# A hybrid attention layer on eight cores: another order of the four programs in the code, and a later wait for the last stores

## The edit

Role 0's program moves from the innermost branch, where it stood first in the code, to the outermost `Else`, where it stands last; roles 1, 2 and 3 follow one another ahead of it. The four stores of the last tile count on a semaphore of their own, `stl`. `finish_stores` leaves that one out, and SyncE waits for it once, behind all four programs, whatever the role.

```diff
-                e = self.load("sp", e, ("st", i, j), "st%d_%d" % (i % SLOTS["xo"], j), [x] + (["xl_%d" % j] if last else []), 1, 1.0 / m)
+                e = self.load("sp", e, ("st", i, j), "stl" if last else "st%d_%d" % (i % SLOTS["xo"], j), [x] + (["xl_%d" % j] if last else []), 1, 1.0 / m)
@@
-        if op[0] == "st":
+        if op[0] == "st" and R.landed[op][0] != "stl":
             w.wait_ge(R.landed[op][0], R.count[R.landed[op][0]])
@@
-        with e.If_ne(role, 3):
-            with e.If_ne(role, 2):
-                with e.If_ne(role, 1):
-                    program(0)
+        with e.If_ne(role, 0):
+            with e.If_ne(role, 3):
+                with e.If_ne(role, 2):
+                    program(1)
                 with e.Else():
-                    program(1)
+                    program(2)
             with e.Else():
-                program(2)
+                program(3)
         with e.Else():
-            program(3)
+            program(0)
@@
         by_role(e, "sp", program)
+
+        e.wait_ge(sems["stl"], 64)
```

## The program it belongs to

```python
h = rms_norm(x, g_in)
(c_q, c_kv, k_pe, z_mla, q_swa, k_swa, v_swa, z_swa, q_mem, z_mem) = split_cols(h @ w_in, IN_SIZES)
y_mla = mla_attention(c_q, c_kv, k_pe, g_q, g_kv, w_uq, w_ukv, cos, sin) * silu(z_mla)   # causal over 64-token chunks
y_swa = swa_attention(q_swa, k_swa, v_swa, sinks, rel_table) * silu(z_swa)               # window of 128
y_mem = memory_attention(q_mem, rms_norm(mem, g_mem), w_mem_kv) * silu(z_mem)            # 256 memory tokens
y = concatenate([y_mla, y_swa, y_mem], axis=-1) @ w_out
out = rms_norm(x + y, g_final)
```

## Baseline

| core | role | tokens | span, us | granted clock |
|---|---|---|---|---|
| 0 | 0 | 1408 | 721.7 | 0.985 |
| 4 | 0 | 1408 | 723.5 | 0.989 |
| 2 | 1 | 1024 | 697.7 | 0.970 |
| 6 | 1 | 1024 | 703.4 | 0.974 |
| 3 | 2 | 896 | 706.6 | 0.989 |
| 7 | 2 | 896 | 704.6 | 0.988 |
| 1 | 3 | 768 | 701.6 | 0.985 |
| 5 | 3 | 768 | 702.2 | 0.988 |

### Its profile

The page is one execution under the profiler, slowest core; times in us unless marked ns, Lnnn a source line. Parts: engine busy times, 40 slices in busy tenths (PEclk is TensorE's granted clock), DMA queues, the critical chain, the costliest instruction groups (busy, mean ns, idle before and its releaser), DMA issues.

```text
span 723.5 us, 10399 instructions; the slowest of 8 cores (697.7 to 723.5 us)
## 1 busy us (share of the span) xinstructions
PE 659.4 (91%) x3562; PEld 317.2 (44%) x3562; DVE 392.2 (54%) x650; ACT 347.1 (48%) x543; POOL 41.2 (6%) x78
## 2 busy tenths in 40 slices
PE   2699999999997989999999998898889999999990
PEld 0244455443333655544445444444434444444440
DVE  1459732556656543454566477868786434334341
ACT  2246421035555524788745787887884322222220
POOL 6101011100000110000000000000000000000000
PEclk9999999999999999999999999999999999999995
DMA  8999603424245378366200010101799444443412
GB/s 185 226 257 303 112 19 73 76 36 81 38 88 138 49 130 143 66 120 136 42 19 12 2 40 5 38 0 41 166 226 228 156 158 159 149 158 138 155 59 69
DMA packets 18748, 77.68 MB, mean 107 GB/s; under 512 B 3112, under 2 KB 4328, under 8 KB 15088
## 3 DMA queue, kind: packets, MB, share of 16 engines
q0 software_dynamic: 8672, 43.82, 30.0%
q1 hardware_dynamic: 10000, 32.96, 13.6%
HBM read 94.08 MB, written 11.53 MB: 146 GB/s over the span
## 4 chain that ended last, share of the span: by engine, by line
PE 73%; DMA 9%; DVE 6%; ACT 4%; issue 3%; SPq 1%; POOL 1%; POOLq 0%; DVEq 0%; ACTq 0%
PE psd L1332 73%; DMA wq_r<-wti 3%; DMA xms_r<-xm 3%; DMA w_r<-wmk 2%; DMA qv_r<-qu_r 1%; DVE gA_r L1823 1%; ACT pmb_r L1773 1%; DVE acc_r L1823 1%; SPq L2287 1%; ACT rim_r L1782 1%; ACT V_r L1756 1%; DVE xm_r L1969 1%; DVE psd L2023 0%; DVE rim_r L1823 0%; ACT rim_r L1634 0%
## 5 line engine op out<-in xcount | busy, mean ns | idle before, releaser
L1332 PE MATMUL psd<-x_r,w_r 128*128 128x512 bf16 (+1 forms) x1152 | 237.1, 361 | 0.0
L1332 PEld LDWEIGHTS psd<-x_r,w_r 128*128 128x128 bf16 x1152 | 111.4, 98 | 114.3 <-issue 4.5
L1332 PE MATMUL psd<-wo_r,gA_r 128*128 128x512 bf16 x352 | 83.1, 379 | 0.1
L1792 ACT ACTIVATE junk_r<-xo_r 128x512 f32<-128x512 f32 x44 | 27.7, 629 | 113.9 <-DVE xo_r L1823 113.9
L1773 ACT ACTIVATE pmb_r<-psd 128x768 bf16<-128x768 f32 (+2 forms) x80 | 66.6, 872 | 7.6 <-PE psd L1332 6.5
L1823 DVE TENSOR_TENSOR xo_r<-psd,xo_r 128x512 f32<-128x512 f32 x44 | 30.3, 689 | 68.2 <-PE psd L1332 68.2
L1332 PE MATMUL psd<-x_r,wkv_r 128*128 128x512 bf16 (+1 forms) x192 | 41.6, 375 | 19.2 <-DMA wkv_r<-wkv 19.2
L1706 ACT ACTIVATE ze_r<-z_r 128x512 f32<-128x512 f32 (+1 forms) x48 | 28.4, 591 | 59.8 <-DVE z_r L1823 59.3
L1332 PEld LDWEIGHTS psd<-wo_r,gA_r 128*128 128x128 bf16 x352 | 34.3, 98 | 41.5 <-issue 0.6
L1332 PE MATMUL psd<-wo_r,gS_r 128*128 128x512 bf16 x176 | 45.2, 379 | 0.0
L1332 PE MATMUL psd<-wo_r,gM_r 128*128 128x512 bf16 x176 | 45.2, 379 | 0.0
(11 more groups left out here) (147 smaller groups left out, 812.5 us busy)
## 6 DMA issues: line engine op xcount, KB each, us to landing
w_r<-wti POOLq DMA_DIRECT2D x24, 512.0 KB, 6.6
xo_r<-xo SPq DMA_DIRECT2D x11, 1024.0 KB, 5.5
out<-xo_r SPq DMA_DIRECT2D x20, 512.0 KB, 3.2
xs_r<-xu POOLq DMA_DIRECT2D x8, 1024.0 KB, 29.9
wo_r<-wo POOLq DMA_DIRECT2D x4, 2048.0 KB, 19.8
w_r<-wmk POOLq DMA_DIRECT2D x8, 512.0 KB, 6.6
xs_r<-xu POOLq DMA_DIRECT2D x4, 768.0 KB, 49.5
wkv_r<-wkv POOLq DMA_DIRECT2D x4, 512.0 KB, 19.3
```

The source lines that it names most:

```text
L1332: return e.matmul(out, lhsT=l, rhs=r, start=s0, stop=s1, skip_group_check=True)
L1792: e.activation(out=M.t[R.ring("junk", n)][:, :], in_=x[:, c * 512:c * 512 + 512], func=AF.Square, accum_out=sv[:, c:c + 1]).then_inc(S["ac ...
```

## On the chip

Faster: a run takes 0.92% less time than it did.

The changed kernel took 717.74 us (median of 7 runs) against 724.11 us for the kernel before on the same chip: ratio 0.9908, 95% interval 0.9886 to 0.9929. It is faster by 0.9%. The ratio leaves out runs in which the cores of one die had a lower granted clock and the time was some per cent longer; of the seven after, five are left (715.44 to 718.79 us, median 716.47 us). The profiled execution took 718.79 us, the longest of the five.

What follows compares the result with a forecast made beforehand. The prediction took cores 0 and 4 (1408 tokens) as the bound, through core 4's jumps out after its last stores: 723.6 - 9.8 (end) + 0.5 (start) = 714.3 us, range 711.5 to 717.8 us.

Steps and rivals of the forecast that it cites:

- The end of role 0: End of core 4: its 12.5 us behind the last store issue shrink to core 1's 2.7 us, 9.8 us off.
- The prediction's sum: Whole kernel: 723.6 us before, minus 9.8 us at the end, plus 0.5 us at the start, gives 714.3 us.
- the stores would land without other engines' code being fetched beside them: Last stores at the end of core 4: they land without code fetches beside them; no separate size given.
- The start: New jump into role 0's program: GpSimd's next load 7.4 us later, TensorE fed by queued loads; 0 to 1 us, 0.5 summed.
- strongest way to slower: Start of role 0: late GpSimd loads starve TensorE 7.4 us, SyncE's late first load adds 6.3; 727.5 us; slower 0.02.
- one jump more: The other programs get one jump more each, 3 to 4 us; core 3 ends near 710 us, below core 4's 714 us.
- The later wait: Wait on the last stores, moved behind all programs: costs no more than before, no gain in the sum.

## Review

### Why the prediction was right, and where one term was not

**The main cause.** The kernel is faster because the two cores with the most tokens (1408, role 0) no longer jump over three other programs when they are done. From the issue of their first last store to the end of the span they took 14.2 and 14.6 us before and 4.5 us after, while the work ahead of that store ended within 0.7 us of where it did. With the new order alone, and the wait for the stores left inside the programs, these two cores also had only 4.6 us left; with the old order and the later wait alone they still had 12.5 us. So the place in the text removed the jumps, and in the old order the later wait is worth some 2 us there.

**The end of role 0, rightly sized.** The prediction took 9.8 us off, from a core whose program already stood last and which ended 2.7 us behind its last issue. Core 4 now ends 2.7 us behind its last issue as well, and cores 0 and 4 got 9.8 and 10.8 us shorter. The prediction's sum, 714.3 us, is a device time, which lies 1.6 us above the slowest core's span in both profiled executions; it stands for a span of 712.7 us, and 712.7 us is what core 4 had, and the median of the later of the two cores over the five runs compared. The prediction's remark that the stores would land without other engines' code being fetched beside them held too: core 4's last stores took 6.1 us to land before, with eight packets on the instruction queues beside them, and 2.6 us after, with none; on core 1 before, also with none, they took 2.5 us.

**The start, right.** The prediction charged 0.5 us, within 0 to 1 us, for the new jump at the start. GpSimd's next load came at 19.20 instead of 11.93 us on core 4, and the first query-weight matmuls at 37.45 instead of 37.39 us; on core 0 they came 0.8 us later. The prediction's reason, that the loads already queued feed TensorE until then, fits this but was not tested by a run. The 13.7 us of its strongest way to slower did not appear.

**The term that was mis-sized: role 2.** The prediction said that one jump more costs the other programs 3 to 4 us, and that core 3 (896 tokens) then ends near 710 us, below core 4. Core 3 ended at 717.2 us in the profiled execution (median of five runs 713.3 us) and core 7, with the same program, at 714.1 us (median 714.1 us). The jump was rightly sized, 3.3 and 3.9 us from the first last store to the end. What the prediction put at nothing is the body of the same program, whose order of work the change doesn't touch: it was 7.3 and 5.6 us later in the profiled execution. In the five runs compared the slowest core was one of role 2 four times, and one of role 0 once. So the sum describes role 0, and a program that was only moved aside set the end. That the measured 717.74 us still lies inside the range, 0.06 us below its upper end (the median of the five runs compared 1.3 us below it), is luck: no term of the sum stood for this loss.

**What moved that body.** With 128 unexecuted TensorE instructions in front of role 2's program, and its jumps and work as in the changed kernel, its two cores issued their last stores 5.7 and 2.4 us earlier in the profiled executions; over the runs compared they ended 1.8 us earlier in the median. In the changed kernel a 16 KB fetch of TensorE's code falls among the packets of a transfer at 420 us that swaps groups of partitions of the rotary queries. On core 7 the swap comes 1.2 us late, TensorE waits 1.2 us longer, and the granted clock falls to 0.59 in the next 3 us, which costs another 1.7 us: 2.9 us in all. In each of four core traces with such a fetch beside this swap VectorE got it 2.6 to 3.1 us behind the last issue, in each of eight without one 1.4 us. With role 2 next to last in the text (one jump, code elsewhere) its cores ended at 704.3 to 708.2 us, role 0 set the time in every run compared, and the kernel took 715.7 us, ratio 0.9877. That is near the 714.3 us of the sum.

**The later wait.** The change also moves the wait for the last stores behind all programs, to which the prediction gave no gain. It has one on role 2: with the new order but the wait inside the programs the kernel took 719.95 us (ratio 0.9944), since role 2 then jumps only when its stores have landed and ends 11.7 and 11.9 us behind its first last store instead of 8.8 and 9.5 us. On role 0 in the new order it has none, 4.6 against 4.5 us.

**Left open.** The swap at 420 us accounts for about 2.9 us on core 7 and 3.3 us on core 3. Core 7 was already 2.1 us behind the kernel before when it got there, and of the 5.7 us that core 3 got back with the code moved about 2.5 us came from earlier, most of them from a stretch around 210 us with a granted clock of 0.53 instead of 1.00. Why the clock was lower there, and whether the place of the code has to do with it, was not tested. With the code moved the bodies of cores 3 and 7 are still 1.5 and 3.2 us later than in the kernel before.

### What to carry to other kernels

When one code image holds several programs, the program of the core that ends last belongs at the end of the text, where it falls out without jumps (here 4.5 us from its first last store to the end instead of 14.2 and 14.6 us); then the next longest has to be checked too, since it inherits them. Put the wait for the last stores behind the jumps, so that they overlap: here that gained 2.4 to 2.9 us on a core with two jumps, some 2 us on one with three, and nothing on one with a single jump. A program that is only moved can change its own time: here its body came 0.8 to 1.0% later in the profiled execution, in part because a code fetch landed among other transfers. Read the bodies of all cores, not only the one that was changed, and more than one execution of each.

### What the runs showed of the hardware

- A jump of 40 ns can cost microseconds behind it: 2.1 to 5.2 us on SyncE over the six profiled executions (core 2 before, 695.3 to 697.4 us; core 4 with the later wait alone, 707.1 to 712.3 us). TensorE's queue shows the jump itself as long, 3.2 to 6.4 us for the programs of roles 0 and 2 (cores 7 and 0 with the later wait alone). Some jumps on SyncE cost only 0.5 us. The innermost of role 0's three did, with or without a wait for the last stores ahead of it (core 0 with the later wait alone left it at 710.2 us and was at the next jump at 710.7 us). The single jump of role 2 in the old order cost 0.5 us with that wait ahead of it and 3.3 and 2.5 us without. But the first of role 2's two jumps in the new order cost 2.6 and 2.9 us behind the wait, so a wait alone does not make a jump cheap; what does wasn't tried.
- A 16 KB code fetch lengthened a swap of 0.2 MB by 1.2 to 1.7 us in four core traces out of four. At that swap TensorE waited for it, 1.9 to 2.4 us instead of 0.7 us. A fetch need not cost time: core 7 of the kernel before had one beside a swap at 411 us, and TensorE had no wait over 0.8 us there.
- The last stores of core 4 (four of 256 KB) took 6.1 us to land before, with eight code packets beside them, and 2.6 us after, with none. Core 1 of the kernel before had none beside its own, and they took 2.5 us.
